# Attention steps of two transformer blocks: a PSUM bank for each score product, one bank for the value sums, and no maximum ahead of the reciprocal

## The edit

The scores' four parts have a bank each, and TensorE takes them in the order 0, 1, 2, 3 without waits on itself between them; a part of the next group waits for the masking of the same part alone. The short transposes go to `stat[1]`. All value sums go to `stat[0]`, so each unit's first product waits until the unit before is read; VectorE reads it (`split`, two operations) at the start of its step instead of at the end. The maximum with 1e-30 on the sums of the selected and window groups is left out. The last keys of the second block go through `stat[0]` too. The wait for the first block's value rows comes ahead of the first short transposes instead of ahead of the first value product.

```diff
         def score_bank(j, group):
-            _, _, _, width = parts_of(group)[j]
-            return psum[min(j, 2)][:, (j == 3) * width:(j == 3) * width + width]
+            return psum[j][:, 0:parts_of(group)[j][3]]
         def turn_bank(j):
-            return (turn + [psum[3]])[min(j, 2)]
+            return (turn + [stat[1]])[min(j, 2)]
...
                     def scores(g):
                         group = sec.groups[g]
-                        for j, after in ((0, 1), (3, 4), (1, 2)):
+                        for j in range(4):
                             if g == 0:
-                                sec.wait_taken(pe, L, last[min(j, 2)])
+                                sec.wait_taken(pe, L, last[j])
                             else:
-                                pe.wait_ge(sec.score_taken, L * 4 * sec.n + (4 * (g - 1) + after))
+                                pe.wait_ge(sec.score_taken, L * 4 * sec.n + (4 * (g - 1) + j + 1))
...
                     def products(g):
-                        bank = stat[unit % 2]
-                        if ready is not None and g == 0:
-                            ready()
-                        if opens(group) and unit >= 2:
-                            pe.wait_ge(sec.pv_taken, L * sec.units + (unit - 1))
+                        bank = stat[0]
+                        if opens(group) and unit >= 1:
+                            pe.wait_ge(sec.pv_taken, L * sec.units + unit)
...
                 def score1(group, banks):
-                    for j in (0, 3, 1, 2):
+                    for j in range(4):
                         e, b, _, width = parts[j]
-                        if j == 2:
-                            if g in shared:
-                                pe.wait_ge(small_done, L * len(shared) + shared.index(g) + 1)
-                            else:
-                                pe.wait_ge(A.score_odd, L * 2 * A.n + (2 * g + 1))
...
                     if kind == "b":
-                        for j in (0, 3, 1, 2):
+                        for j in range(4):
                             e, b, _, width = parts[j]
-                            if j == 2:
-                                pe.wait_ge(A.score_odd, L * 2 * A.n + (2 * g + 1))
...
             def score2(group, banks):
-                for j in (0, 3, 1, 2):
+                for j in range(4):
                     e, b, _, width = parts[j]
-                    if j == 2:
-                        pe.wait_ge(B.score_odd, 2 * g + 1)
...
                 def inverse(g, size):
-                    if sec.groups[g][0] in ("sel", "win"):
-                        dve.tensor_scalar(rsum[:, c:c + 2], rsum[:, c:c + 2], 1e-30, None, ALU.max)
-                        dve.drain()
                     dve.reciprocal(rinv[:, at:at + 2], rsum[:, c:c + 2]).then_inc(sec.inverse_ready, 1)
                     dve.drain()

-                unit = 0
                 for i in range(sec.n + LAG_PV + 1):
                     beside(i)
+                    g = i - LAG_PV - 1
+                    if g >= 0 and closes(sec.groups[g]):
+                        kind, h, _ = sec.groups[g]
+                        dve.wait_ge(sec.pv_done, L * sec.n + (g + 1))
+                        split(stat[0][:, :], target(kind, h // 2)).then_inc(sec.pv_taken, 1)
                     if 1 <= i <= sec.n:
                         inverse(i - 1, 0)
                     if i < sec.n:
                         masked(i, 0)
                     if 1 <= i <= sec.n:
                         inverse(i - 1, 1)
                     if i < sec.n:
                         masked(i, 1)
-                    g = i - LAG_PV - 1
-                    if g >= 0 and closes(sec.groups[g]):
-                        kind, h, _ = sec.groups[g]
-                        dve.wait_ge(sec.pv_done, L * sec.n + (g + 1))
-                        split(stat[unit % 2][:, :], target(kind, h // 2)).then_inc(sec.pv_taken, 1)
-                        unit += 1
+                dve.drain()
```

More of the change, by code:

```diff
@@ L443, in two_blocks_kernel @@
         values_done = sem("values_done")
-        small_done = sem("small_done")
         values_taken = sem("values_taken")
@@ L677, in turns @@
                         parts = parts_of(sec.groups[g])
-                        if g == 0:
-                            sec.wait_taken(pe, L, last[3])
                         for j in range(4):
+                            if (g, j) == (0, 2) and ready is not None:
+                                ready()
                             pe.wait_ge(sec.prob_done, L * 4 * sec.n + (4 * g + j + 1))
@@ L872, in values_over @@
                     plain(pe)
-                shared = [n for n, group in enumerate(GROUPS_1) if group[0] == "b" or group[2] == 1]
                 def score1(group, banks):
                     kind, h, half = group
-                    parts, g = parts_of(group), GROUPS_1.index(group)
-                    for j in (0, 3, 1, 2):
+                    parts = parts_of(group)
+                    for j in range(4):
                         e, b, _, width = parts[j]
-                        if j == 2:
-                            if g in shared:
-                                pe.wait_ge(small_done, L * len(shared) + shared.index(g) + 1)
-                            else:
-                                pe.wait_ge(A.score_odd, L * 2 * A.n + (2 * g + 1))
                         r, keys, queries = slice(e * HD, e * HD + HD), slice(0, width), slice(b * P, (b + 1) * P)
                         q, k = (qn, kn) if kind == "b" else (qa, ka)
-                        ins = pe.matmul(banks[j], q[r, h // 2, queries], k[r, h // 2, keys], start=(j != 2),
+                        ins = pe.matmul(banks[j], q[r, h // 2, queries], k[r, h // 2, keys], start=True,
                                         stop=(kind == "a" and b == 0), skip_group_check=True)
@@ L891, in score1 @@
                             ins.then_inc(A.score_odd if e else A.score_even, 1)
-                        elif j == 3:
-                            ins.then_inc(small_done, 1)
                     if kind == "b":
-                        for j in (0, 3, 1, 2):
+                        for j in range(4):
                             e, b, _, width = parts[j]
-                            if j == 2:
-                                pe.wait_ge(A.score_odd, L * 2 * A.n + (2 * g + 1))
                             at, queries = (h + e) % 4 * ROPE, slice(b * P, (b + 1) * P)
@@ L1048, in products @@
                     for k in (2 * part, 2 * part + 1):
-                        ins = matmul(stat[1][:, :], weight(), h_mix(k), start=(k == 0), stop=(k == DC - 1),
+                        ins = matmul(stat[0][:, :], weight(), h_mix(k), start=(k == 0), stop=(k == DC - 1),
                                      skip_group_check=True)
@@ L1058, in compressed_values @@
                     return False
-                if h == 2:
+                if h == 0:
                     pe.wait_ge(keys_taken, 1)
@@ L1072, in score2 @@
                     plain(pe)
-                parts, g = parts_of(group), GROUPS_2.index(group)
-                for j in (0, 3, 1, 2):
+                parts = parts_of(group)
+                for j in range(4):
                     e, b, _, width = parts[j]
-                    if j == 2:
-                        pe.wait_ge(B.score_odd, 2 * g + 1)
                     r, keys, queries = slice(e * HD, e * HD + HD), slice(0, width), slice(b * P, (b + 1) * P)
                     q, key, at = (aq, ak, h // 2) if kind == "A" else (bq, ksl if kind == "sel" else kw, h // 4)
-                    pe.matmul(banks[j], q[r, h // 2, queries], key[r, at, keys], start=(j != 2), stop=True,
+                    pe.matmul(banks[j], q[r, h // 2, queries], key[r, at, keys], start=True, stop=True,
                               skip_group_check=True).then_inc(B.score_odd if e else B.score_even, 1)
@@ L1429, in take_keys @@
                 act.wait_ge(keys_done, 1)
-                act.activation(ak[:, 3, :], stat[1][:, :], ACT.Copy).then_inc(keys_taken, 1)
+                act.activation(ak[:, 3, :], stat[0][:, :], ACT.Copy).then_inc(keys_taken, 1)
                 load_strips(strips, 1, strips_last_in)
@@ L1574, in masked @@
                         part = parts_of(group)[j]
[L1575 to L1578, removed]
+                        first = j < 2 and group[0] + str(group[2]) != "a0"
+                        dve.wait_ge(sec.score_odd if j % 2 else sec.score_even, L * 2 * sec.n + (2 * g + 2 - first))
                         if g >= 3:
```

## What the kernel has to compute

```python
# first block, per block of 128 queries
logits = einsum('bthd,bshd->bhts', qb, k) * scale        # b: nope part and rope part of each head
logits = where(mask, logits, -inf)
p = softmax(logits, axis=-1)
out = einsum('bhts,bshd->bthd', p, v)
# second block, selected and window branches
sc = einsum('bgrqd,bgqkd->bgrqk', q, kg) * SCALE + bias
p = masked_softmax(sc, mask)
o_b = gate[..., 0:1] * o_cmp + gate[..., 1:2] * o_slc + gate[..., 2:3] * o_win
```

## Baseline

| | us |
|---|---|
| median of 3 runs | 2345.66 |
| lowest to highest | 2344.48 to 2347.24 |
| the profiled execution, its own time | 2345.87 |
| its span | 2343.9 |

### One profiled run, no edit

The page is one execution under the profiler, slowest core; times in us unless marked ns, Lnnn a source line. Parts: engine busy times, 40 slices in busy tenths (PEclk is TensorE's granted clock), DMA queues, the critical chain, the costliest instruction groups (busy, mean ns, idle before and its releaser), DMA issues.

```text
span 2343.9 us, 34546 instructions
## 1 busy us (share of the span) xinstructions
PE 2304.1 (98%) x11106; PEld 1784.8 (76%) x11106; DVE 1039.9 (44%) x2044; ACT 608.3 (26%) x1299; POOL 1622.8 (69%) x942
## 2 busy tenths in 40 slices
PE   7999999999999999999999999999999999999997
PEld 5666788878888876667888788888787677888886
DVE  5776543364314346765534643143544644110112
ACT  4333610231001233337102311012322763000001
POOL 6564477777777775645777777777766657777775
PEclk9999999999999999999999999999999999999999
DMA  6222023222222222220222222222363002222222
GB/s 208 72 81 91 20 81 99 90 90 95 93 96 93 93 98 68 78 99 20 79 92 95 89 94 91 98 91 98 128 225 99 20 19 90 91 97 91 98 90 90
DMA packets 61584, 212.62 MB, mean 91 GB/s; under 512 B 6344, under 2 KB 6728, under 8 KB 61328
## 3 DMA queue, kind: packets, MB, share of 16 engines
q1 hardware_dynamic: 54368, 194.38, 25.4%
q10 hardware_dynamic: 7088, 16.58, 2.1%
HBM read 208.78 MB, written 10.01 MB: 93 GB/s over the span
## 4 chain that ended last, share of the span: by engine, by line
PE 92%; DVE 2%; issue 2%; ACT 1%; DVEq 1%; POOL 1%; DMA 0%; ACTq 0%; SPq 0%; POOLq 0%
PE out_tile L533 78%; PE out_tile L888 2%; PE stat L708 2%; PE out_tile L1080 1%; PE turned L686 1%; PE out_tile L901 1%; PE stat L533 1%; PE out_tile L775 1%; DVEq L1557 1%; PE turned L659 1%; POOL w_lo L2022 1%; ACT arena L1218 0%; PE out_tile L686 0%; PE out_tile L910 0%; POOL w_hi L2016 0%
## 5 line engine op out<-in xcount | busy, mean ns | idle before, releaser
L533 PE MATMUL out_tile<-arena_r,w_hi 128*128 128x512 f32 (+1 forms) x5240 | 1641.2, 394 | 0.0
L533 PEld LDWEIGHTS out_tile<-arena_r,w_hi 128*128 128x128 f32 x5240 | 984.7, 188 | 232.3 <-issue 1.9
L533 PE MATMUL out_tile<-arena_r,w_lo 128*128 128x512 f32 (+1 forms) x2620 | 1042.2, 398 | 9.1 <-POOL w_lo L2022 6.7
L2016 POOL TENSOR_TENSOR w_hi<-weight_ring,cst 128x1024 fp32r<-128x1024 f32 x342 | 646.3, 1890 | 533.4 <-PE out_tile L533 470.2
L2022 POOL TENSOR_TENSOR w_lo<-weight_ring,w_hi 128x1024 fp32r<-128x1024 f32 x342 | 822.6, 2405 | 26.8
L533 PEld LDWEIGHTS out_tile<-arena_r,w_lo 128*128 128x128 f32 x2620 | 492.8, 188 | 151.6 <-issue 26.0
L1536 DVE TENSOR_TENSOR x<-out_tile,x 128x512 f32<-128x512 f32 x72 | 49.8, 692 | 359.6 <-PE out_tile L533 359.5
L1354 ACT ACTIVATE work<-out_tile,p 128x512 f32<-128x512 f32 x88 | 65.9, 774 | 411.9 <-PE out_tile L533 411.9
L1810 DVE SCALAR_TENSOR_TENSOR work<-out_tile,p,work 128x511 f32<-128x511 f32 x88 | 65.6, 745 | 224.5 <-ACT work L1354 224.5
L2061 POOL TENSOR_SCALAR work<-work,small 128x384 f32<-128x384 f32 (+3 forms) x108 | 56.4, 536 | 76.7 <-DVE small L1593 58.5
L1225 ACT ACTIVATE work<-work,small 128x384 f32<-128x384 f32 (+3 forms) x152 | 83.3, 559 | 38.2 <-DVE small L1583 38.2
(11 more groups left out here) (227 smaller groups left out, 1975.3 us busy)
## 6 DMA issues: line engine op xcount, KB each, us to landing
weight_ring<-stream SPq DMA_DIRECT2D x356, 512.0 KB, 3.5
arena<-bias_rows ACTq DMA_DIRECT2D x4, 2048.0 KB, 11.1
bias_rows<-bias_kept ACTq DMA_DIRECT2D x2, 2556.0 KB, 21.9
bias_rows<-bias_kept SPq DMA_DIRECT2D x1, 2556.0 KB, 14.9
x<-x_t SPq DMA_DIRECT2D x4, 512.0 KB, 8.3
arena<-w ACTq DMA_DIRECT2D x1, 2048.0 KB, 7.8
out_t<-arena SPq DMA_DIRECT2D x8, 256.0 KB, 2.2
cst<-consts SPq DMA_DIRECT2D x1, 576.0 KB, 13.5
```

Source lines behind the costliest of these rows:

```text
L533: ins = pe.matmul(out, l, r, start=start and n == 0, stop=stop and n == 2, **kw)
L2016: pool.tensor_tensor(blocks_of(w_hi[:, s % SPLIT, :], used), blocks_of(ring[:, s, :], used), cols(cst, C_ONE).unsqueeze(1).to_broadcast([P ...
```

## Timing with the edit

New time over old: 0.9898, so faster.

| | before | after |
|---|---|---|
| median, us | 2346.45 (4 runs) | 2321.87 (4 runs) |
| lowest to highest | 2344.48 to 2348.08 | 2321.29 to 2324.72 |
| ratio, 95% interval | | 0.9898 (0.9881 to 0.9915) |
| profiled span | 2343.9 | 2320.1 |

What follows compares the result with a forecast made beforehand. The prediction took TensorE as the limit in the attention stretches, so only its own work and idle time pay. 2345.7 - 3 (second block idle) - 1 (first block idle) - 2 (pairing) = 2339.7 us, range 2332 to 2345.

Steps and rivals of the forecast that it cites:

- the wait it called hidden: Score passes: TensorE's wait for the small product, 0.25 us on the weight loader, is hidden behind the big one in flight.
- Busy 20.00 of 20 us: Second block's last steps: TensorE is the limit, 187 instructions in 20 us; slow steps, at 172, come nearly to that rate.
- Idle time of the second block: Ahead of the second block's scores: TensorE waits 3.6 us, 3.4 for VectorE's masking; maxima out and split moved save 3 us.
- Pairing of equal widths: Score passes of widths 384 and 256: equal widths on two row halves save 0.1 us in some 36, half counted: 2 us.
- One bank for value sums: Value sums: the split, two operations of 0.69 us, is covered by next scores (1.68 us) and transposes; not waited for.
- Idle time of the first block: First block's attention: about 0.3 us in 20 are idle on TensorE; 1 us of that comes back.
- The slower side: Split ahead of masking: probabilities 1.4 us later, transposes or value sums wait 0.5 us in 24 units; about 2352 us, chance 0.09 slower.

## Afterwards

### Why the prediction was wrong: the wait it called hidden was the main cost

The forecast was 2339.7 us in a range of 2332 to 2345; the time was 2321.87 us (2346.45 before). The direction was right, the size four times too small. A score pass makes four parts: 0 and 1 are the wide ones, on the lower and the upper 64 rows of TensorE, 2 and 3 the narrow ones on the same halves. The measured main cause is TensorE's wait on itself in the middle of each such pass: ahead of part 2 it waited until part 3 was done. With everything else of the change kept, the old order of the score parts without the wait took 2321.33 us, and with the wait 2347.54 us: 26.2 us. The passes account for 23.8 of them; the other 2.4 fit short falls of the granted clock, which the trace with the wait has in two places of the attention sections (0.66 over 5 us each) and the one without it in neither.

**The step that failed** was the sentence that the wait for the small product "is hidden behind the big one already in flight". The prediction saw the weight loader stand 0.25 us there and gave it the price of zero. In fact the scores have only 64 rows (32 in the rope part), so two products run side by side on different rows, and part 2 belongs to the rows of part 0, where its weights are held up. In the pass of widths 512 and 128 the loader stood 0.67 us. Without the wait a pass of eight matmuls takes 1.35 us instead of 1.68, for either set of widths; 72 passes give 23.8 us, and TensorE's busy time on the score lines fell by 25.1 us.

**Why the wait was so long**: part 2 waited for part 3, a small product that itself was over early, but it had been issued behind the big part 0. With the same wait kept and part 3 issued first, the kernel took 2324.17 us, so 23.4 of the 26.2 us went away without taking out one wait. The trace times the signal. In the kernel before, in a pass of widths 512 and 128, part 3's last matmul ended at 245.38 us and part 0's at 246.01, and part 3's semaphore rose at 246.04; with part 3 issued first it rose 0.01 us after part 3's own end. By the Trainium skill, "TensorE: Matmul & The Clock Gate", section "The mechanism", matmuls in different row groups overlap but finish strictly in the order of issue. By that rule a signal of part 3 comes no earlier than the end of part 0, and the trace agrees, with the 0.03 us between 246.01 and 246.04. The same place has the starts in that order too; there the trace differs, as part 3's second matmul starts at 245.11 us and part 0's, issued ahead of it, at 245.42.

**"Busy 20.00 of 20 us" taken as TensorE's ceiling**: the sum let the slow steps of the second block come up to the rate of its fastest ones, 187 products in 20 us. Those were busy without a gap and had the same half-empty passes. After, 193 to 198 products run in 20 us of the four stretches from 1800 to 1880 us, at a busy time of 19.06 to 19.96 us. A busy digit counts a stretch as full when one product is in flight on half the rows.

**Idle time of the second block, 3 us expected**: about right, and the maximum was a cause. Leaving the maximum out of the kernel before, alone, gave 4.9 us (interval 2.6 to 7.0), with TensorE's wait for the masking down from 3.4 to 0.7 us; runs with the same mean clock lie about 3 us apart. In the changed kernel, with the maximum put back, it took 2328.69 us, 6.8 us more, and the waits for the masking grew from 2.0 to 6.4 us. One other reason given there was wrong: in both kernels the waits for all four maskings stand ahead of the first score product (the loop of waits ends before `score` is called), so the change does not let each score wait for its own masking alone, as both the prediction and the section on the change say. What the split's new place is worth was not tried alone.

**Pairing of equal widths, 2 us expected**: nothing measurable. With no wait between the parts the orders 0, 3, 1, 2 and 0, 1, 2, 3 took 2321.33 and 2321.87 us.

**One bank for value sums, 0 us expected**: missed. In the body of a section nobody waits for the split, as forecast, but the steps at the end of a section have no scores to cover it, and the next unit's products stand 1.6 us in each of three sections, 4.9 us. The fourth score bank adds 0.6 us at the start of each layer's section in the first block (1.2 us), since the first scores now wait for four emptied banks. Together 6.1 us. The changed kernel with order and wait put back, so without the maximum and with the new banks, was slower than the kernel before without its maximum by 6.0 us, of which 4.7 us are time in which TensorE is not busy.

**Idle time of the first block, 1 us expected back**: it grew. In each layer's section TensorE stands 3.5 us against 1.7 before. The waits for masking went from 0.6 us (four short ones) to 1.0 us (one, early in the section at 214 us), and 0.8 us ahead of the first transposes are gone; the value sums and the fourth bank add the 1.6 and 0.6 us named above.

**The slower side**, transposes and sums held up 0.5 us in each of 24 units (2352 us), did not come: apart from the 4.9 us at the sections' ends, TensorE's waits ahead of the value products went from 1.2 to 0.9 us.

The ledger in us, from the kernel before: maximum out -4.9; banks and split +6.0; wait out -26.2; order of the parts +0.5, which is none. The sum is -24.6. It has to be, since the terms are differences of medians taken one on top of the other; another order of taking them would share it out differently, as the maximum's 4.9 and 6.8 us show. The banks were not tried without the split's new place; the 6.0 us are put down to them by the waits in the trace alone. Any of the terms can hold a share of the clock. Executions with a mean clock of 0.998 have spans of 2341.8 to 2342.2 us before and 2319.4 to 2320.1 us after, 22 us apart, so some 2 us of the 24.6 come with the clock. In the trace of before the clock fell to half within 213 to 218 us, after TensorE had stood 0.8 us ahead of the first transposes, and within 940 to 945 us, outside the sections; in the kernel before without its maximum it did not fall after the same 0.8 us. What makes it fall stays open.

### What to carry to other kernels

Where products use part of the array's rows, "TensorE busy" is no ceiling: compare how many products run per microsecond in the stretch, or the length of one pass with the same pass where nothing waits. In this kernel a wait of TensorE on its own earlier product lasted until the product issued ahead of that one was through, so put the awaited product first, or give the two a bank each. The first is the cheaper one here by an estimate from the runs: awaiting a product that goes out first cost 2.8 us, the banks about 6. The kernel before without its maximum (2341.57 us), with part 3 in front and its banks as they were, would come to 2341.57 - 23.4 = 2318 us, or 2321 by the lengths of the passes alone (20.2 us); no run tried it. When a bank is taken from a double buffer, look at the last steps of the section, where the work that covered the reading has run out.

### What the runs showed of the hardware that was not expected

- A small product's signal waited for a bigger one issued before it on other rows. It rose 0.66 us after the small one's own end with 512 and 128 columns and 0.23 us after it with 384 and 256, each time 0.03 us after the end of the bigger one; issued first, it was signalled 0.01 us after its own end. The weights behind the wait came 1.20 and 0.98 us after the pass began.
- The starts do not follow the order of the signals: the small product's second matmul started at 245.11 us, that of the bigger one, issued before it, at 245.42, and the small one was still not signalled until the bigger one had ended.
- With products of equal width issued one behind the other on the two row halves, in the pass at 247.92 us, the first matmuls of the two started 6 ns apart and the second ones, 0.53 us later, 7 ns apart: the halves run side by side, and the pass took the same 1.35 us as with the order 0, 3, 1, 2.
- A wait that is met in time costs nothing measurable in the middle of a pass: with part 3 first and 128 wide the pass with the wait took the same 1.35 us.
- The digits of 40 slices show a full clock while the granted clock is 0.50 from 214 to 217 us.
